# A decoder block on eight cores: the first weights loaded by channel halves, and three tiles of the second norm transposed by DMA

**Profile.** How to read it: one execution, slowest core, us unless ns; L and a number is a source line. 1 busy time by engine, 2 the same in 40 slices (tenths; PEclk the granted TensorE clock), 3 DMA queues, 4 the chain that set the end, 5 groups by cost and what they waited for, 6 DMA issues and landing times.

```text
span 1000.8 us, 18523 instructions; the slowest of 8 cores (997.1 to 1000.8 us)
## 1 busy us (share of the span) xinstructions
PE 938.3 (94%) x5152; PEld 413.3 (41%) x5152; DVE 689.5 (69%) x1045; ACT 553.7 (55%) x763; POOL 28.5 (3%) x55
## 2 busy tenths in 40 slices
PE   0389999999999989999999999999999999999998
PEld 0234444444434434343434344444444444444443
DVE  1156967867756888987877787967646666665557
ACT  3167889999898878989888931442231111111110
POOL 3000000000000000000000000000000000000000
PEclk9989999999999999999999999999999999999999
DMA  8998202100622251244454567045054041300013
GB/s 166 159 210 191 85 2 53 33 1 1 149 60 69 90 148 38 44 85 84 82 87 71 91 166 244 22 77 93 1 85 77 9 84 22 64 1 1 22 79 153
DMA packets 15502, 80.07 MB, mean 80 GB/s; under 512 B 1712, under 2 KB 1840, under 8 KB 9648
## 3 DMA queue, kind: packets, MB, share of 16 engines
q0 software_dynamic: 7344, 50.33, 29.1%
q1 hardware_dynamic: 8064, 28.56, 8.0%
HBM read 118.73 MB, written 8.39 MB: 127 GB/s over the span
## 4 chain that ended last, share of the span: by engine, by line
PE 88%; DMA 4%; DVE 3%; issue 3%; ACT 2%; DVEq 0%; SPq 0%; POOL 0%; ACTq 0%; POOLq 0%
PE ps L1061 22%; PE ps L1049 22%; PE ps L984 8%; PE ps L1078 6%; PE ps L1028 5%; PE ps L954 5%; PE ps L1072 5%; PE ps L1109 4%; PE ps L1092 4%; PE ps L971 3%; DMA arena<-w_ada 2%; DMA arena<-x 1%; PE ps L1113 1%; PE ps L940 1%; PE ps L1014 1%
## 5 line engine op out<-in xcount | busy, mean ns | idle before, releaser
L1061 PE MATMUL ps<-arena 128*128 128x512 bf16 x1024 | 228.3, 379 | 1.5 <-DVE arena L1392 1.5
L1049 PE MATMUL ps<-arena 128*128 128x512 bf16 x1024 | 228.6, 379 | 0.2 <-issue 0.2
L1419 DVE TENSOR_TENSOR arena<-arena 128x1024 bf16<-128x1024 f32 (+3 forms) x160 | 169.6, 1060 | 61.3 <-ACT arena L1231 59.6
L1204 ACT ACTIVATE arena<-ps 128x512 f32<-128x512 f32 x96 | 57.2, 597 | 242.0 <-PE ps L1049 240.3
L1216 ACT ACTIVATE arena<-ps 128x1024 f32<-128x1024 f32 (+3 forms) x160 | 143.6, 897 | 31.4 <-PE ps L1113 19.2
L1231 ACT ACTIVATE arena<-ps 128x1024 f32<-128x1024 f32 (+3 forms) x160 | 142.7, 892 | 26.4 <-PE ps L1078 24.5
L1392 DVE TENSOR_TENSOR arena<-arena 128x512 bf16<-128x512 f32 x128 | 88.6, 693 | 96.8 <-ACT arena L1204 93.4
L1224 ACT ACTIVATE arena<-arena 128x1024 bf16<-128x1024 f32 (+3 forms) x160 | 149.2, 932 | 8.7 <-ACT arena L1216 0.4
L1061 PEld LDWEIGHTS ps<-arena 128*128 128x128 bf16 x1024 | 98.2, 98 | 121.3 <-issue 7.0
L1049 PEld LDWEIGHTS ps<-arena 128*128 128x128 bf16 x1024 | 98.7, 98 | 118.4 <-issue 3.4
L1399 DVE TENSOR_TENSOR arena<-ps,arena 128x512 f32<-128x512 f32 x128 | 88.4, 690 | 30.5 <-PE ps L1061 27.8
(11 more groups left out here) (90 smaller groups left out, 642.0 us busy)
## 6 DMA issues: line engine op xcount, KB each, us to landing
arena<-w_ff POOLq DMA_DIRECT2D x28, 1024.0 KB, 14.7
arena<-w_ada POOLq DMA_DIRECT2D x12, 1024.0 KB, 10.2
arena<-x SPq DMA_DIRECT2D x16, 512.0 KB, 10.2
out<-arena SPq DMA_DIRECT2D x15, 512.0 KB, 2.6
arena<-x SPq DMA_DIRECT2D x3, 2048.0 KB, 23.8
arena<-w_in POOLq DMA_DIRECT2D x5, 1024.0 KB, 50.7
arena<-w_out SPq DMA_DIRECT2D x8, 512.0 KB, 4.2
arena<-x POOLq DMA_DIRECT2D x4, 512.0 KB, 42.9
```

Of the source, the lines that this page charges most:

```text
L1049: last = pe.matmul(bank(BANK[g]), lhsT=ring[base + h][:, kc % 4, ffc * 128:(ffc + 1) * 128], rhs=h2T[t][:, kc, :], start=kc == 0, stop=kc ...
L1061: last = pe.matmul(bank(BANK[g]), lhsT=gT[s % 2][:, ffc, tbi * 128:(tbi + 1) * 128], rhs=ring[base + 2 + h][:, ffc % 4, fh * 512:(fh + 1) ...
L1419: dve.tensor_tensor(out=a_v[n % NA][:, :, qlo:512], in0=u_v[n % 4][:, :, qlo:512], in1=r_v[n % 2][:, :, qlo:512], op=ALU.mult).then_inc(v_ ...
```

**Starting point.**

| what | before |
|---|---|
| median of 3 runs | 1000.77 us (1000.01 to 1001.67) |
| the profiled execution's own time | 1002.4 us |
| its span, slowest core | 1000.8 us (the cores: 997.1 to 1000.8) |
| TensorE matmul busy | 938.3 us, 94% |
| VectorE busy | 689.5 us, 69% |
| ScalarE busy | 553.7 us, 55% |
| TensorE's share of the chain that ended last | 88% |
| DMA's share of that chain | 4% |

**Task.**

```python
mod = silu(c) @ w_ada + b_ada                      # 6 vectors of 1024
shift1, scale1, gate1, shift2, scale2, gate2 = split(mod, 6)
h = rms_norm(x, norm1_g) * (1 + scale1) + shift1
b_gate, c_gate, u, q, k, v = split(h @ w_in)       # w_in is 1024 x 3072
y_conv = b_gate * causal_depthwise_conv(c_gate * u, conv_w)
q, k = rms_norm of each head of 64, 8 heads
y_attn = stick_breaking_attention(q, k, v)
mix = concat(rms_norm(y_conv), rms_norm(y_attn))
x = x + gate1 * (mix @ w_out)
h2 = rms_norm(x, norm2_g) * (1 + scale2) + shift2
x = x + gate2 * (square(relu(h2 @ w_ff1)) @ w_ff2) # w_ff1 is 1024 x 4096
```

**Modification.** The head's `w_ada` blocks are loaded in the order 2, 0, 3, 1, and between the pairs come the halves of the q and k blocks of `w_in` that belong to channels 0 to 511; scale and shift are formed for each half of the channels. Seven q/k groups run their first half of the contraction ahead of their second. The transposes of channels 512 to 1023 in tile 0 are evicted by ScalarE unscaled, and VectorE scales them in place (`TM`). The four blocks of `w_ada` no longer start before the second part of `x` has landed; `x` is issued ahead of the small constants. For tiles 1 to 3 of the second norm the TensorE transposes `N` fall away: four SyncE transfers with `transpose=True` each bring 128 tokens x 1024 channels from `xn2` to `h2T`, and the scale and shift are then applied in place in SBUF. `NN` of a tile, which writes the shared `xn2`, waits for the transfer of the tile before. The planner's constants also change, so its order of the tasks is another one throughout. `TURN1` is empty, so its branches do nothing.

```diff
-ADA_HEAD = (0, 1, 2, 3)
+ADA_HEAD = (2, 0, 3, 1)
 ADA_MID = (6, 7, 8, 9, 4, 5, 11, 10)
 GATE = (4, 5, 10, 11)
+TURN1 = ()
+TURN2 = (1, 2, 3)
 
 
 def on_act(task):
 
     k = task[0]
     if k == "T":
-        return task[1] == 0 and task[2] % 2 == 0
+        return task[1] == 0 and (task[2] > 3 or task[2] % 2 == 0)
...
-    return task[0] == "Q" and task[1] == 0 and task[2] < 4
+    return task[0] == "Q" and task[1] == 0 and task[2] < 7
...
-    norm2 = lambda t: [("N", t, kc) for kc in range(8)]
...
+    norm2 = lambda t: [("N", t, kc) for kc in range(8)] if t not in TURN2 else []
...
-    q = [("A", ci) for ci in ADA_HEAD] + norm(0)
-    q += [("Q", 0, m, h) for h in range(2) for m in range(4)] + [("Q", 0, m, h) for m in range(4, 8) for h in range(2)]
+    q = norm(0) + [("A", ci) for ci in ADA_HEAD]
+    q += [("Q", 0, m, h) for h in range(2) for m in range(7)] + [("Q", 0, 7, h) for h in range(2)]
...
-QFIRST = 2.0
+QFIRST = 4
...
-AGE_A, AGE_D, AGE_S = 1.0, 0.0, 10.0
-LOOK = 80
+AGE_A, AGE_D, AGE_S = 0, 1, 10
+LOOK = 30
...
-                    if o[1][0] == "Q" and sum(1 for g in bank if g[0] == "Q" and ("D", ("QB",) + g[1:]) not in fin) >= (5 if len(banks()) == 8 else 1):
+                    if o[1][0] == "Q" and sum(1 for g in bank if g[0] == "Q" and ("D", ("QB",) + g[1:]) not in fin) >= (7 if len(banks()) == 8 else 1):
...
             name, mb = dma[e].pop(0)
+            if mb == 0.0:
+                now[e] = t + 1.5
+                done(("M", name), t + (8.0 if links > t else 4.5))
+                continue
...
+        for b in range(2):
+            sp.dma_start(out=xs[0][b], in_=x_d[b * 128:(b + 1) * 128, :]).then_inc(ld_xs[0][b], 16)
...
+        for b in range(2, 4):
+            sp.dma_start(out=xs[0][b], in_=x_d[b * 128:(b + 1) * 128, :]).then_inc(ld_xs[0][b], 16)
...
+        for t in TURN2:
+            sp.wait_ge(p_o, NU)
+            for b in range(4):
+                sp.wait_ge(v_ev, VEV[("NN", t, b)])
+                sp.dma_start(out=h2T[t][:, :, b * 128:(b + 1) * 128], in_=xn2[t][:, b, :], transpose=True).then_inc(ld_turn2[t][b], 16)
...
+        def win_half(f, h, landed):
+            pool.dma_start(out=flat(win[f])[:, 2048 * h:2048 * h + 2048], in_=win_d[f * 128:(f + 1) * 128, 2048 * h:2048 * h + 2048]).then_inc(landed, 16)
...
-            if ci == 1:
+            if ci == ADA_HEAD[0]:
                 pool.wait_ge(ld_xs[0][1], 16)
             pool.dma_start(out=flat(wa_head[ci]), in_=ada_src(ci)).then_inc(ld_wah[ci], 16)
-        for h, landed in ((0, ld_win[3]), (1, ld_win3b)):
-            pool.dma_start(out=flat(win[3])[:, 2048 * h:2048 * h + 2048], in_=win_d[3 * 128:4 * 128, 2048 * h:2048 * h + 2048]).then_inc(landed, 16)
-        for f in (4, 5):
-            win_load(f)
+            if ci == ADA_HEAD[1]:
+                for f in (3, 4):
+                    win_half(f, 0, ld_win[f])
+        for f in (3, 4):
+            win_half(f, 1, ld_winb[f])
+        win_load(5)
...
-        def h_ready(t):
-            pe.wait_ge(v_ev, max(VEV[("T", t, kc)] for kc in range(8) if not on_act(("T", t, kc))))
-            if t == 0:
-                pe.wait_ge(a_ev, max(AEV[("T", 0, kc)] for kc in range(0, 8, 2)))
+        def h_ready(t, hs=(0, 1)):
+            if t:
+                pe.wait_ge(v_ev, max(VEV[("TM" if t in TURN1 else "T", t, kc)] for h in hs for kc in range(4 * h, 4 * h + 4)))
+            else:
+                if 0 in hs:
+                    pe.wait_ge(v_ev, max(VEV[("T", 0, kc)] for kc in (1, 3)))
+                    pe.wait_ge(a_ev, max(AEV[("T", 0, kc)] for kc in (0, 2)))
+                if 1 in hs:
+                    pe.wait_ge(v_ev, max(VEV[("TM", 0, kc)] for kc in range(4, 8)))
...
-                    h_ready(t)
+                    h_ready(t, (0,))
                     if t == 0:
                         pe.wait_ge(ld_win[f], 16)
-                elif t == 0 and f == 3:
-                    pe.wait_ge(ld_win3b, 16)
+                else:
+                    h_ready(t, (1,))
+                    if t == 0:
+                        pe.wait_ge(ld_winb[f], 16)
...
-                act.wait_ge(v_mod1, 2)
                 act.wait_ge(p_fill, FILL[task])
-                act.activation(out=hT[0][:, kc, :], in_=bank_bf(BANK[task]), func=AF.Identity, scale=sm(SM_A1 + kc), bias=sm(SM_S1 + kc)).then_inc(a_ev, 1)
+                if kc > 3:
+                    act.activation(out=hT[0][:, kc, :], in_=bank_bf(BANK[task]), func=AF.Identity).then_inc(a_ev, 1)
+                else:
+                    act.wait_ge(v_mod1, 2)
+                    act.activation(out=hT[0][:, kc, :], in_=bank_bf(BANK[task]), func=AF.Identity, scale=sm(SM_A1 + kc), bias=sm(SM_S1 + kc)).then_inc(a_ev, 1)
             if k == "Q":
...
+                if t in TURN2:
+                    for b in range(4):
+                        act.wait_ge(ld_turn2[t][b], 16)
+                else:
+                    act.wait_ge(p_fill, FILL[task])
+                    if t == 3:
+                        act.wait_ge(v_a, NU)
+                act.activation(out=h2T[t][:, kc, :], in_=h2T[t][:, kc, :] if t in TURN2 else bank_bf(BANK[task]), func=AF.Identity, scale=sm(SM_A2 + kc), bias=sm(SM_S2 + kc)).then_inc(a_ev, 1)
...
+            if k == "TM":
+                t, kc = task[1:]
+                if t:
+                    for b in range(4):
+                        dve.wait_ge(ld_turn1[t][b], 16)
+                else:
+                    dve.wait_ge(a_ev, AEV[("T", 0, kc)])
+                dve.tensor_scalar(out=hT[t % 2][:, kc, :], in0=hT[t % 2][:, kc, :], scalar1=sm(SM_A1 + kc), scalar2=sm(SM_S1 + kc), op0=ALU.mult, op1=ALU.add).then_inc(v_ev, 1)
...
-                if ci == 3:
-                    dve.wait_ge(v_ev, max(VEV[("A", c)] for c in ADA_HEAD))
-                    dve.scalar_tensor_tensor(out=sm(SM_A1, 8), in0=sm(SM_MODT + 8, 8), scalar=1.0, in1=vecs[:, V_G1:V_G1 + 8], op0=ALU.add, op1=ALU.mult).then_inc(v_mod1, 1)
-                    dve.tensor_copy(sm(SM_S1, 8), sm(SM_MODT, 8)).then_inc(v_mod1, 1)
-                    dve.wait_ge(v_mod1, 2)
+                if ci < 2:
+                    o = 4 * ci
+                    dve.wait_ge(v_ev, max(VEV[("A", ci)], VEV[("A", ci + 2)]))
+                    dve.scalar_tensor_tensor(out=sm(SM_A1 + o, 4), in0=sm(SM_MODT + 8 + o, 4), scalar=1.0, in1=vecs[:, V_G1 + o:V_G1 + o + 4], op0=ALU.add, op1=ALU.mult).then_inc(v_mod1, 1)
+                    dve.tensor_copy(sm(SM_S1 + o, 4), sm(SM_MODT + o, 4)).then_inc(v_mod1, 1)
...
+                    if t - 1 in TURN2:
+                        dve.wait_ge(ld_turn2[t - 1][tbi], 16)
...
+                dve.tensor_scalar(out=h2T[t][:, kc, :], in0=h2T[t][:, kc, :] if t in TURN2 else bank_bf(BANK[task]), scalar1=sm(SM_A2 + kc), scalar2=sm(SM_S2 + kc), op0=ALU.mult, op1=ALU.add).then_inc(v_ev, 1)
```

More of the change, by code:

```diff
@@ L79, in filler @@
     conv = lambda t: [("C", t, j, p, h) for j in range(4) for p in range(3) for h in range(2)]
-    norm = lambda t: [("T", t, kc) for kc in range(8)]
+    norm = lambda t: [("T", t, kc) for kc in range(8)] if t not in TURN1 else []
     qk = lambda t, m: [("Q", t, m, 0), ("Q", t, m, 1), ("Q", t, 4 + m, 0), ("Q", t, 4 + m, 1)]
@@ L151, in took @@
             return {"AU": 0.065, "AL": 0.107, "AR": 0.05}[k] + 0.836e-3 * 2 * (512 - qlo_of(t[1]))
+        if k == "N" and t[1] in TURN2:
+            return 0.5
         return {"X": 0.97, "XR": 0.49, "T": 0.68, "Q": 0.5, "QB": 0.575, "QE": 0.535, "RS": 0.5, "NS": 0.97, "NR": 0.5, "N": 0.68, "F1": 0.5}[k]
+    if k == "N" and t[1] in TURN2:
+        return 0.25
     if k == "VA":
@@ L167, in took @@
     if k == "A":
-        return 0.61 if t[1] in GATE else (0.5 if t[1] == 3 else 0.09)
-    return {"X": 1.14, "XN": 0.665, "T": 0.455, "QB": 0.665, "V": 0.6, "SC": 0.08, "SA": 0.08, "AF": 0.3, "W": 1.2, "O": 0.67, "NS": 1.15, "NN": 0.67,
+        return 0.61 if t[1] in GATE else (0.4 if t[1] < 2 else 0.09)
+    return {"X": 1.14, "XN": 0.665, "T": 0.455, "TM": 0.25, "QB": 0.665, "V": 0.6, "SC": 0.08, "SA": 0.08, "AF": 0.3, "W": 1.2, "O": 0.67, "NS": 1.15, "NN": 0.67,
             "N": 0.455, "F2": 1.41}[k]
@@ L251, in plan @@
             w = tile_ops(t - 2, Q) if t >= 2 else []
-            op("P", x, *[("D", ("XN", t, b)) for b in range(4)], *w, ("P", ("A", 3)) if t == 0 and kc >= 6 else None)
-            op("A" if on_act(x) else "D", x, ("P", x), *([("D", ("A", c)) for c in ADA_HEAD]))
-        hT = lambda t: [("A" if on_act(("T", t, kc)) else "D", ("T", t, kc)) for kc in range(8)]
+            op("P", x, *[("D", ("XN", t, b)) for b in range(4)], *w)
+            op("A" if on_act(x) else "D", x, ("P", x), *([("D", ("A", c)) for c in ADA_HEAD if t or c % 2 == 0]) if t or kc < 4 else [])
+            if t == 0 and kc > 3:
+                op("D", ("TM", t, kc), ("A", x), ("D", ("A", 1)))
```

(102 more changed lines are left out.)

**Effect.** Run time went up by 1.1%.

The changed kernel takes 1012.56 us (median of 4 runs, 1011.67 to 1012.74) against 1000.94 us for the kernel before: ratio 1.0111, 95% interval 1.0096 to 1.0126. It is slower by about 11 us.

What follows compares the result with a forecast made beforehand. The prediction took TensorE to bound the kernel. Gains of 3.5 us in the head and 6.1 from transposes, less 1.5 of waiting, made 8.1 us off, so 992.7 us, range 985.5 to 1003.

Steps and rivals of the forecast that it cites:

- TensorE sets the end: Whole kernel: TensorE, 94% busy and 88% of the chain that ended last, bounds the time; shortening its work or idle time counts fully.
- 6.1 us of transposes come off: Second norm, three tiles: 1.79 us of transposes and 0.23 us of issue each leave TensorE, 6.1 us in all.
- The transfers hide, but for 1.5 us at tile 1: Second norm: transfers run behind TensorE's other work; tile 1, covered only by 10.37 us of output matmuls, costs 1.5 us.
- The likeliest case: Whole kernel: 8.1 us come off, giving 992.7 us; faster by over 0.2% had chance 0.76.
- The prediction's way to the slower side: Second norm: transfers slowed beside MLP weight loads hold TensorE some 6 us at tiles 1 and 2; about 1007 us; slower: 0.17.
- 3.5 us from the head: Kernel start: 28 q/k matmuls, 7.54 us, run before the last w_ada blocks land; half credited, about 3.5 us gained.
- The new order counts as nothing, give or take two: Whole kernel: the planner's new task order changes the time by nothing, within two us either way.
- The sum: Whole kernel: 3.5 us from the head plus 6.1 from transposes minus 1.5 of waiting gives 8.1 us off.

**Why the prediction was wrong.**

**The main cause.** The kernel became slower, 1012.56 us, because four 1 MB weight loads of the MLP were in flight while the transposing transfers of the second norm's tile 2 had to land. Two of these took 29.1 and 27.6 us instead of about 3, and TensorE stood idle for 19.3 to 21.4 us on the eight cores and then ran 16 matmuls at a slower pace, some 2.2 us more. With nothing changed but the start of these four loads, put behind the transfers, the kernel took 990.25 us, 22.3 us less, and every transfer landed within 4.1 us. With only two of the loads beside the transfers it took 1000.38 us, TensorE waited 8.5 us, and the last transfer landed at 671.1 us, right behind the second load (670.3).

**TensorE sets the end.** Held: TensorE's wait before tile 2 and its loss of pace, 21.5 to 23.6 us together, answer to the 22.3 us that the kernel gained without them; with two loads they are 10.2 us and the kernel took 10.1 us more.

**6.1 us of transposes come off.** The prediction took three tiles at 2.02 us each. It held, and was a little small: with the transposes put back on TensorE and all else as changed the kernel took 998.0 us, against 990.25 with transfers that met no loads, 7.8 us.

**The transfers hide, but for 1.5 us at tile 1.** This is the step that failed. The transfers were to run behind other matmuls of TensorE, and tile 1 was named the tight one, with 10.37 us of output projection as its cover; it cost nothing, since its transfers ran alone and landed in about 3 us. Tile 2 had more cover, 14 us of the MLP step before it, and it was there that the wait arose: 19.3 to 21.4 us where the sum had nothing. The count looked at the length of the cover and not at what else is in flight during it. The trace of the kernel before had shown the loads, four of them issued right behind the output projection, with the DMA engines busy 0.79 of the 13.7 us that followed. Its window (busy time of TensorE's matmuls, of its weight loads, of VectorE, ScalarE and GpSimd, whose four instructions are these loads, then the granted clock, the DMA share and GB/s):

```profile
660.50:674.20 13.70, 13.70 (x65) 6.25 (x64) 7.39 (x11) 5.96 (x13) 2.49 (x4) 1.00 0.79 122
```

The likeliest case priced the transfers as if alone. The prediction's way to the slower side, the transfers stretched beside the MLP's weight loads and VectorE standing at the shared `xn2`, is what happened, but it was given 6 us for each of two tiles, 1007 us in all, and a chance of 0.17; measured were 19.3 to 21.4 us at one tile.

**3.5 us from the head.** The prediction credited half of the 7.54 us of q/k matmuls that could now run before the last `w_ada` blocks. The number came out by luck, the reason did not. With the transposes put back and all else as changed the kernel gained 3.5 us (ratio 0.9965). But the new head under the planner's old constants took 1003.1 us, a ratio of 1.0012, so early first halves are not worth 3.5 us by themselves. In the mean of the eight cores the last `w_ada` block is used 3.5 us later than before, the second halves start at 48.5 us where the projections began at 46.4, and attention starts at 72.0 instead of 66.5 us. The 27 or 28 early matmuls fill time that had been idle; the gain came only together with the new constants, and by which of the planner's choices stays open.

**The new order counts as nothing, give or take two.** Wrong in size: the planner's new constants alone, on the kernel before, made it 1008.53 us, 7 us slower. Under the new head they took off 5.1 us (1003.1 to 998.0), and this gain stood in for the one that the head alone did not give.

**The sum.** Without the collision the sum of 8.1 us would have been a little too small: 990.25 us was measured where 992.7 was forecast. One missing term, the wait that the weight loads cause at tile 2, outweighed all the others.

**What to carry to other kernels.**

Before work is moved from a compute engine to a transfer, list the transfers already in flight in the stretch in which the new one must land, and their bytes; the time of a lone transfer, 3 us here, says nothing of a stretch with four loads queued, where it was 29. Where such loads are not urgent, as here, where they started 18 us later and nobody waited, one wait in front of them keeps the gain: 990.25 us against 1012.56. And constants of a planner are part of a change: measure them alone and together with the edit, as here they cost 7 us without it and gained 5.1 us with it.

**What the runs showed of the hardware.**

- A transposing transfer of 128 x 1024 two-byte elements lands in 3.0 to 4.1 us when alone, and the issuing instruction takes 1.2 us of SyncE. Beside four weight loads, two landings took 29.1 and 27.6 us and the longest issuing instruction 23.6 us: SyncE itself is held, and the next transposing transfer in its order could be issued only at 680.3 us.
- Between 656 and 668 us, 264 packets of weights and 200 of transposing transfers passed, with 1.91 and 0.05 MB; between 668 and 680 us it was 258 and 506. The counts are of one order, the bytes are not. That turns by packet are the cause is inferred from these counts and not shown; no run changed a packet's size. What the runs do show is that the transfers land when the loads beside them have: 683.3 us behind 682.7 with four loads, 671.1 behind 670.3 with two. "DMA: Bandwidth & Descriptors" of the Trainium skill gives, under latency and other measured facts, 261 GB/s as the transposing rate in one kernel. Here, with the loads gone, the queue moved 0.85 MB between 682 and 686 us, 213 GB/s, with a short gap at its start, and from 682.8 to 684.0 us it ran at 260 GB/s, close to the page's figure; beside the loads it moved 0.05 MB in 12 us, about 4 GB/s.
- After some 20 us of idle time TensorE's granted clock was 0.50, the 1.2 GHz level, and the next 16 matmuls took 5.71 us where 16 at full pace take 3.5; after a wait of 8.5 us the next 16 took 5.13 us.
